# Gates and norms computed with tokens on partitions, the sample's query on TensorE, and a weight ring with other slots

**Profiler page.** How to read it: one execution, slowest core, us unless ns; L and a number is a source line. 1 busy time by engine, 2 the same in 40 slices (tenths; PEclk the granted TensorE clock), 3 DMA queues, 4 the chain that set the end, 5 groups by cost and what they waited for, 6 DMA issues and landing times.

```text
span 352.0 us, 7240 instructions; the slowest of 8 cores (343.3 to 352.0 us)
## 1 busy us (share of the span) xinstructions
PE 289.8 (82%) x2942; PEld 181.5 (52%) x2942; DVE 248.2 (71%) x385; ACT 106.1 (30%) x199; POOL 169.5 (48%) x213
## 2 busy tenths in 40 slices
PE   7897789878869997299999993899499987668773
PEld 7566268425665797146847952443266434123523
DVE  0729989999670376075519859689699999896694
ACT  2540283078758000000110530300211334323321
POOL 2467999400005999899899300001000176592800
PEclk9899969989969999659999997676879999999996
DMA  7994267153699999949330999999999999999951
GB/s 169 313 330 153 82 222 253 61 127 112 150 329 275 314 330 302 285 118 259 162 121 12 284 283 365 301 316 333 296 304 319 348 332 344 295 320 336 331 230 32
DMA packets 23929, 86.66 MB, mean 246 GB/s; under 512 B 2844, under 2 KB 3236, under 8 KB 23256
## 3 DMA queue, kind: packets, MB, share of 16 engines
q1 hardware_dynamic: 23464, 84.89, 76.3%
q0 software_dynamic: 288, 1.22, 1.0%
q10 hardware_dynamic: 144, 0.10, 0.2%
HBM read 84.71 MB, written 1.48 MB: 245 GB/s over the span
## 4 chain that ended last, share of the span: by engine, by line
PE 41%; DMA 23%; DVE 22%; ACT 7%; issue 6%; SPq 0%; DVEq 0%; ACTq 0%
DMA w<-wst 20%; PE ps L1284 15%; DVE ps L891 6%; PE ps L1468 4%; PE ps L1519 4%; DVE sample_sums L891 3%; DMA c_own_sample<-c_own 3%; PE ps L1335 3%; PE ps L1428 3%; PE ps L1336 2%; PE ps L1297 2%; ACT u_by_step L575 2%; DVE ps L1218 2%; DVE ps L889 1%; DVE u_own L915 1%
## 5 line engine op out<-in xcount | busy, mean ns | idle before, releaser
L1218 DVE SCALAR_TENSOR_TENSOR ps<-w,ffn_in_sample,ps 128x512 f32<-128x512 f32 (+1 forms) x72 | 51.2, 711 | 4.8 <-DVE ps L1218 0.5
L1284 PE MATMUL ps<-w,ffn_in 128*64 128x256 f32 (+1 forms) x384 | 45.8, 383 | 8.3 <-DMA w<-wst 8.0
L841 POOL TENSOR_TENSOR sample_down<-sample_down,sample_products 128x1024 f32<-128x1024 f32 x15 | 35.5, 2365 | 17.0 <-ACT sample_products L708 15.2
L891 DVE SCALAR_TENSOR_TENSOR ps<-w,h_own_and_samples,ps 128x1024 f32<-128x1024 f32 x30 | 38.6, 1287 | 6.6 <-DMA w<-wst 3.9
L1284 PEld LDWEIGHTS ps<-w,ffn_in 128*64 128x64 f32 x384 | 25.9, 143 | 27.6 <-DMA w<-wst 12.4
L421 POOL TENSOR_TENSOR tree_product<-s_states,abar_powers 128x896 f32<-128x896 f32 (+11 forms) x16 | 17.0, 1061 | 45.3 <-ACT s_states L613 44.1
L1284 PE MATMUL ps<-w,h_own_and_samples 128*64 128x512 f32 x128 | 30.9, 635 | 4.5 <-DMA w<-wst 2.4
L1284 PE MATMUL ps<-w,hidden 128*64 128x512 f32 x88 | 22.0, 607 | 6.3 <-DMA w<-wst 6.1
L708 ACT ACTIVATE sample_products<-w,hidden_sample 128x1024 f32<-128x1024 f32 x16 | 18.1, 1146 | 26.4 <-DVE hidden_sample L1232 16.4
L575 ACT COPY u_by_step<-u_before 32x224 f32<-32x224 f32 x32 | 18.9, 591 | 15.8 <-DVE u_own L915 15.1
L1335 PE MATMUL ps<-x_gained,w 128*128 128x257 f32 x64 | 22.1, 430 | 1.3 <-DMA w<-wst 1.2
(11 more groups left out here) (372 smaller groups left out, 573.8 us busy)
## 6 DMA issues: line engine op xcount, KB each, us to landing
w<-wst SPq DMA_DIRECT2D x140, 512.0 KB, 18.3
x_tokens<-xtok SPq DMA_DIRECT2D x1, 2048.0 KB, 15.8
x_features<-xt SPq DMA_DIRECT2D x3, 520.0 KB, 10.5
v_part_weights<-wv_part SPq DMA_DIRECT2D x1, 1024.0 KB, 14.5
c_own_sample<-c_own SPq DMA_DIRECT2D x1, 1024.0 KB, 11.5
c_part_samples<-c_part SPq DMA_DIRECT2D x1, 1024.0 KB, 7.0
out_cs<-c_part_samples POOLq DMA_DIRECT2D x1, 1024.0 KB, 11.1
x_features<-xt SPq DMA_DIRECT2D x2, 260.0 KB, 5.3
```

The source lines that it names most:

```text
L841: tt(down[:], down[:], PR[i % 2][:], ALU.add).then_inc(sample_added, 1)
L891: ins = stt(out if last_out is None else last_out, W[SLOT[n]][:], x, out, ALU.mult, ALU.add)
L1218: ins = stt(up_s[:, c % 2, int(which), 0:w] if k == KC - 1 else part, src, hfs[:, k:k + 1], part, ALU.mult, ALU.add)
L1284: last = mm(out[OWN * j:OWN * j + OWN, :], x, w[:, n * j:n * j + n], start=start, stop=stop)
```

**Old kernel.**

| what | value |
|---|---|
| time, median of three runs | 356.93 us (356.4 to 363.09) |
| profiled execution, its own time / span of the slowest core | 353.74 / 352.0 us |
| busy share PE, DVE, ACT, POOL | 82%, 71%, 30%, 48% |
| HBM read, mean rate | 84.71 MB, 245 GB/s over the span |
| chain that ended last: PE, DMA, DVE, ACT, issue | 41%, 23%, 22%, 7%, 6% |
| u projection, 257-column products (L1335), and 256-column ones (L1336) | x64, 22.1 us busy; x64, 20.9 us busy |

**Reference program.**

```python
h = rmsnorm(x, g_mix)
proj = h @ w_in + b_in                      # q, k, v, o, ig, fg, u, gates A and B
lf = log_sigmoid(fg)
b = cumsum(lf); dmat = b_t - b_s + ig_s     # causal, stabilised by a running max m
hA = mlstm(q, k, v, ig, lf, C0, n0, m0)     # matrix memory, new C, n, m
yA = (sigmoid(o) * rmsnorm(hA) * g_hn) @ w_a
yS = gelu(s5(u))                            # complex diagonal scan
yB = (yS * sigmoid(yS @ w_glu + b_glu)) @ w_b
x = x + (sigmoid(gA) * yA + sigmoid(gB) * yB) @ w_out
x = x + (silu(hf @ w_ff1) * (hf @ w_ff3)) @ w_ff2   # hf = rmsnorm(x, g_ffn)
```

**Change tried.** Gate logits are computed with tokens on the partitions (the tokens' tile is the stationary operand, 8 columns move), so that gates, log sigmoids and the offsets are [128, 4, 8] tiles; the running sums are products with a triangular tile; the rows come back by TensorE for the running max. The norms of tokens are made as columns too, and the bias of u is added in PSUM by a product with the square roots. The sample's row of Q is a product on TensorE in each Q unit, so VectorE takes no unit of u or Q. The product with the sample's own memory C is one row product ahead of the scores, its load comes right behind `xs_done`. Four more slots are in the ring from the start (11, not 7), seven K units go to slots used once, two slots wait for the scores and four for the K parts.

```diff
-AFTER_ROWS, AFTER_VALUES, AFTER_KEYS, AFTER_MEMORY, AFTER_S5, SLOTS_END = 7, 12, 14, 18, 22, 26
+AFTER_HEADS, AFTER_VALUES, AFTER_KEYS, AFTER_MEMORY, AFTER_S5, AFTER_X, SLOTS_END = 11, 12, 14, 18, 22, 26, 30
...
-JOINS = ((0, range(AFTER_ROWS)), (N_O + 2, range(AFTER_ROWS, AFTER_VALUES)), (AT_GA + 4, range(AFTER_KEYS, AFTER_MEMORY)),
-         (AT_V, range(AFTER_VALUES, AFTER_KEYS)), (N_FF, range(AFTER_MEMORY, AFTER_S5)), (N_FF + 8, range(AFTER_S5, SLOTS_END)))
+JOINS = ((0, range(AFTER_HEADS)), (N_GB + 3, range(AFTER_HEADS, AFTER_VALUES)), (AT_GA + 4, range(AFTER_VALUES, AFTER_KEYS)),
+         (AT_GA + 6, range(AFTER_KEYS, AFTER_MEMORY)), (N_FF, range(AFTER_MEMORY, AFTER_S5)), (N_FF + 8, range(AFTER_S5, AFTER_X)))
+ONCE = {**{N_KT + i: AFTER_X + i for i in range(4)}, **{N_KT + 4 + i: AFTER_MEMORY + i for i in range(3)}}
...
-BY_DVE = [n for n in range(N_UNITS) if n not in AT_U and n not in BY_ACT]
+BY_DVE = [n for n in range(N_KT, N_UNITS) if n not in BY_ACT]
...
-                elif SLOT[n] == AFTER_ROWS:
-                    sp.wait_ge(small_made, SMALLS)
-                elif SLOT[n] == AFTER_VALUES - 1:
+                if SLOT[n] == AFTER_X:
+                    sp.wait_ge(sq_ready, KC)
+                    sp.wait_ge(h_own_ready, 1)
+                elif n == N_GB + 3:
                     sp.wait_ge(gt_done, H)
-                elif SLOT[n] == AFTER_VALUES:
-                    sp.wait_ge(qc_done, 1)
-                elif SLOT[n] == AFTER_KEYS:
-                    sp.wait_ge(k8_done, 1)
-                elif SLOT[n] == AFTER_MEMORY:
+                elif n == AT_GA + 4:
+                    sp.wait_ge(sc_done, 2)
+                elif n == AT_GA + 6:
+                    sp.wait_ge(k_done, 1)
+                elif n == N_FF:
...
-            for n in range(N_O, N_GB):
+            for n in range(N_O, N_GB + 3):
                 load(n)
+            sp.wait_ge(unit_used, N_KT + 7)
+            sp.wait_ge(sample_taken, 1 + BY_DVE.index(N_KT + 6))
             sp.dma_start(WK[:], wk_part).then_inc(part_in, 16)
             sp.dma_start(WV[:], wv_part).then_inc(part_in, 16)
             sp.dma_start(bk_row[:], row_p[0:1, ROW["b_k_part"][0]:ROW["b_k_part"][1]].broadcast_to([P, P])).then_inc(part_in, 16)
-            for n in range(N_GB, N_GB + 4):
-                load(n)
+            load(N_GB + 3)
...
             sp.wait_ge(xs_done, PAIRS)
+            sp.dma_start(C_OWN[:], c_own).then_inc(c_in, 16)
             sp.dma_start(XT[:], xtok).then_inc(xtok_in, 16)
             in_pairs(gB, bias_gates[1][0:OWN, :], ab_in)
             in_pairs(gA, bias_gates[2][0:OWN, :], ab_in)
-            for n in range(N_GB + 4, AT_GA + 4):
-                load(n)
...
-            sp.wait_ge(sc_done, 2)
-            sp.dma_start(C_OWN[:], c_own).then_inc(c_in, 16)
-            for n in range(AT_GA + 4, N_A + 4):
+            for n in range(N_GB + 4, N_A + 4):
                 load(n)
             sp.wait_ge(unit_used, AT_V + KC)
             sp.dma_start(C_PART[:], c_part).then_inc(cpart_in, 16)
...
-                a, valid = (4, 0)[c % 2], cv("valid")
+                a = (4, 0)[c % 2]
                 dve.wait_ge(unit_used, AT_U[c] + 1)
-                own.add(tt(u_raw[:, 0:U_HALF], ps[:, a, 0:U_HALF], rb[:, 0:U_HALF], ALU.mult))
-                own.do(tt(u_raw[:, U_HALF:], ps[:, a + 1, 0:PAST + T - U_HALF], rb[:, U_HALF:PAST + T], ALU.mult))
-                own.add(stt(uP[:, c, :], u_raw[:, 0:PAST], cv("b_u")[:, c:c + 1], valid, ALU.add, ALU.mult))
-                ts(uO[:, c, :], u_raw[:, PAST:], cv("b_u")[:, c:c + 1], None, ALU.add).then_inc(u_ready, 1)
-
-            dve.wait_ge(row_mms, 1)
-            bg = cv("b_gate")
-            for dst, r in ((ig, 0), (fg, 32)):
-                a, b = slice(r, r + H), slice(OWN + r, OWN + r + H)
-                own.add(tt(dst[:, 0:SEQ], ps[a, 2, :], rb[a, 0:SEQ], ALU.mult))
-                own.add(tt(dst[:, SEQ:SLOTS], ps[a, 3, 0:NS], rb[a, SEQ:SLOTS], ALU.mult))
-                own.add(tt(lf[:, 0:SEQ], ps[b, 2, :], rb[b, 0:SEQ], ALU.mult))
-                own.do(tt(lf[:, SEQ:SLOTS], ps[b, 3, 0:NS], rb[b, SEQ:SLOTS], ALU.mult))
-                own.do(stt(dst[:], lf[:], bg[a, :], dst[:], ALU.add, ALU.add))
-            stt(ab[:], fg[:], -1.0, fg[:], ALU.mult, ALU.min).then_inc(gate_rows, 1)
-            dve.wait_ge(col_in, 32)
+                own.add(tt(uP[:, c, :], ps[:, a, 0:PAST], rbv[:], ALU.mult))
+                tt(uO[:, c, :], ps[:, a + 1, 0:T], rbo[:, 0:T], ALU.mult).then_inc(u_ready, 1)
...
+            own.do(tt(rbv[:], ps[:, 6, 0:PAST], cv("valid"), ALU.mult))
             take_u(0)
...
-            matvec(AT_Q, range(0, 2), h_s)
+            own.add(ts(mn[:], fgc, 0.0, None, ALU.min))
+            own.add(ts(lf8, fg8, 0.0, None, ALU.min))
+            own.do(ts(tvc[:], validc, -1.0, FAR, ALU.add, ALU.mult))
...
+            tt(lfc[:, :, H:], lfc[:, :, 0:H], over_heads(validc), ALU.mult).then_inc(gate_cols, 1)
             take_u(1)
-            matvec(AT_Q, range(2, 8), h_s)
-            dve.wait_ge(row_mms, 2)
-            dve.tensor_copy(rcol[:], ps[:, 3, 100:104]).then_inc(gate_rows, 1)
-            dve.wait_ge(gate_rows, 2)
-            tt(diag[:], bc(ident, 1, [P, KC, P]), bc(hO[:, :, OWN], 2, [P, KC, P]), ALU.mult).then_inc(diag_ready, 1)
+            dve.wait_ge(rows_done, 1)
+            own.do(dve.tensor_copy(cx[:], ps[:, 7, 16:16 + 2 * H + SC * 2 * H]))
...
-            take_u(3)
...
+            dve.wait_ge(hb_ready, 1)
             dve.wait_ge(qb_done, 1)
             dve.tensor_copy(QB[:], ps[:, 4, 0:H * OWN]).then_inc(qb_ready, 1)
-            dve.wait_ge(hb_ready, 1)
-            keys(range(0, 2))
-            own.add(tt(gv[:], ig[:, 0:SEQ], call[:], ALU.subtract))
-            own.do(tt(one4[:, 0:1], call[:, SEQ - 1:SEQ], cum[:, SEQ - 1:SEQ], ALU.subtract))
...
                 mm(ps[:, 7, 0:P], ones[:], ones[:], start=True, stop=True)
 
             def gates(k):
-                r = OWN * (k % 2)
-                mm(ps[r:r + 36, 2, :], WG[:, k, :], XG[:, k, 0:SEQ], start=k < 2, stop=k >= KC - 2)
-                return mm(ps[r:r + 36, 3, 0:NS], WG[:, k, :], XG[:, k, SEQ:SLOTS], start=k < 2, stop=k >= KC - 2)
+                for i in range(SC):
+                    for q in range(0, P, OWN):
+                        mm(ps[q:q + OWN, 2, 2 * H * i:2 * H * i + 2 * H], XG[:, k, P * i + q:P * i + q + OWN], W8[:, k, :],
+                           start=k == 0 and i == 0, stop=k == KC - 1, skip_group_check=True)
+                return mm(ps[0:36, 3, 0:NS], WG[:, k, :], XG[:, k, SEQ:SLOTS], start=k == 0, stop=k == KC - 1)
...
-                mm(ps[:, a, 0:U_HALF], w[:, P * k:P * k + P], XG[:, k, 0:U_HALF], start=k == 0, stop=k == KC - 1)
-                return mm(ps[:, a + 1, 0:PAST + T - U_HALF], w[:, P * k:P * k + P], XG[:, k, U_HALF:PAST + T], start=k == 0, stop=k == KC - 1)
-
...
+                mm(ps[:, a, 0:PAST], w[:, P * k:P * k + P], XG[:, k, 0:PAST], start=k == 0, stop=False)
+                mm(ps[:, a + 1, 0:T], w[:, P * k:P * k + P], XG[:, k, PAST:PAST + T], start=k == 0, stop=False)
+
+            def bias_u(a, c):
+
+                mm(ps[:, a, 0:PAST], dbu[:, c, :], SQ[:, 0:PAST], start=False, stop=True)
+                mm(ps[:, a + 1, 0:T], dbu[:, c, :], SQ[:, PAST:PAST + T], start=False, stop=True).then_inc(unit_used, 1)
...
-            dense(2, own_h)
-            pe.wait_ge(rb_ready, 1)
+
+            def query(k):
+                w = unit()
+                halves(ps[:, 2, :], HALF, own_h(k), w, k == 0, k == KC - 1)
+                for g in range(H):
+                    last = mm(ps[32 * g:32 * g + 32, 3, 0:DH], hO[:, k, OWN:T].broadcast_to([P, 32]), w[:, DH * g:DH * g + DH], start=k == 0, stop=k == KC - 1)
+                last.then_inc(unit_used, 1)
+
+            query(0)
+            query(1)
+            pe.wait_ge(gate_cols, 1)
             for i in range(SC):
-                last = spread(3, 100 + i, rb[0:1, P * i:P * i + P], ones[0:1, 0:1])
-            last.then_inc(row_mms, 1)
+                mm(ps[:, 7, 16:16 + 2 * H], ones[:], lfc[:, i, :], start=i == 0, stop=i == SC - 1)
+            cum = ps[:, 7, 24:24 + SC * 2 * H].rearrange("p (i g) -> p i g", i=SC)
+            mm(cum, UT[:], lfc[:], start=True, stop=False, skip_group_check=True)
+            for i in range(1, SC):
+                last = mm(cum[:, i:], ones[:], lfc[:, 0:SC - i], start=False, stop=i == SC - 1, skip_group_check=True)
+            last.then_inc(rows_done, 1)
+            for k in range(2, 6):
+                query(k)
...
+            for i in range(SC):
+                mm(ps[0:H, 6, P * i:P * i + P], av[:, i, :], ident, start=True, stop=True)
+                mm(ps[32:32 + H, 6, P * i:P * i + P], gv[:, i, :], ident, start=True, stop=True)
+            mm(ps[0:H, 7, P:2 * P], cx[:, 2 * H + 2 * H * (SC - 1) + H:2 * H + 2 * H * SC], ident, start=True, stop=True)
+            for i in range(SC):
```

(137 more changed lines are left out.)

173 lines of the change are left out of this document (93 added, 80 removed).

**Forecast.** VectorE and TensorE by turns were to bound the chain to the S5 states, full DMA weight loads from about 200 to 340 us. 356.9 - 1 (to the states) - 8 (scores to gate B) = 348 us, range 336 to 358.

**Effect.** Run time went up by 1.3%.

The changed kernel took 360.49 us (median of four runs, 359.78 to 361.75) against 356.66 us before: ratio 1.0133, 95% interval 1.0081 to 1.0184. It is slower by 1.3%, and outside the range of 336 to 358 us. The profiled execution took 361.75 us. Times are medians of all executions of a kernel, ratios leave out those in which one die ran over 1% longer than the other at a lower clock or which lay over 1.5% above the kernel's fastest.

What follows compares the result with a forecast made beforehand.

Steps and rivals of the forecast that it cites:

- the first term of the sum: Start to the end of the S5 states: 0 to 5 us shorter, likeliest 1.
- the gates' new form: TensorE before the S5 states end: gates by many small products and weight loads add 0 to 5 us.
- the end of the waits: TensorE before the S5 states end: a slow clock after waits was set against the added work, without its own size.
- the added work: TensorE before the S5 states end: Q row, u's bias, broadcasts, gates and 65-column products, over 15 us, set against idle time.
- products of few columns: TensorE before the S5 states end: 65-column products may be bound by their weight loads, up to 3 us.
- The second term: Between scores and gate B: 9 us back from earlier load and fewer products, less 1 us for the row product.
- VectorE's relief: VectorE before 90 us: loses about 30 us of Q matvecs, reciprocal, u tiles and rows; little becomes time.
- The slots that came early: DMA at 60 to 70 us: four extra slots and seven used once fill the gap, but alone only move it.
- The way named for a slower end: Before the states: over 15 us of TensorE work falls on the chain, small products starve, row product waits for C; end 365 us.

**Why the prediction was wrong.**

The prediction was 348 us, from the 356.9 us of before less 1 us up to the end of the S5 states and less 8 us between there and gate B; measured were 360.5 us, outside its range of 336 to 358 us.

**The main cause of the measured time is TensorE's clock between 15 and 43 us on one core.** The gates' logits are now 16 instructions of 8 moving columns for each of eight feature tiles, set between the wide products of u. On the slowest core the granted clock was 0.50 (1.2 GHz, not 2.4) from 15.4 to 42.7 us, 27 us in all, with TensorE busy 10.00 of 10 us in the windows from 20 to 40 us, and 13.6 us of full-clock work were lost. With the narrow instructions of six tiles replaced by one product of 512 columns each, in the same place and with the same time on TensorE (1.10 us for two tiles, 1.08 in the narrow form), the kernel took 352.42 us, and ten executions of ten stayed below 354.3. With the same instructions left out it took 350.35 us. The changed kernel beside the first of these took 356.33 us at best and 361.4, 364.8 and 379.1 us in its other executions. Both replacements leave six tiles' sums out of the logits. That is what the runs show: without the narrow form of these products no profiled core stayed at half clock for more than 7 us before 45 us. They do not show that it alone holds the clock for the whole stretch: on the slowest core the last of these products ended at 25.8 us, and the clock came back 17 us later, behind other small products of the change (1 to 4 moving columns, up to 37.5 us) and 5 us of wide ones. Those small products are in both runs just named and let no core fall there. What they add once the clock is down was not tried.

**The step that failed is the first term of the sum**, "the stage up to the S5 states gets 0 to 5 us shorter, likeliest 1". It got 15.6 us longer on the slowest core (the states ended at 124.4 us, before at 108.7) and 1.3 us longer on the earliest core, one with a full clock (110.1). On the median core it got 3.9 us longer (112.7, before 108.8). Two errors are in it, of unlike size. The large one, 14.3 us (124.4 less 110.1), is the clock: I priced the gates' new form at 0 to 5 us of work and asked only how long the instructions take, not whether they hold the clock; I even booked the end of the waits as a gain in clock. The small one, 2.3 us on that core (1 us shorter was forecast, 1.3 longer came), is that idle time would cover all of the added work. It covered most of it: a step of u, one feature tile's part of a u tile, took 0.975 us, before 0.865 (3.5 us in all), the bias of u 0.98 us for each of four tiles, and a core with a full clock still lost only 1.3 to 2.6 us. With u's products again of 257 and 256 columns two cores with one short fall ended the states 2.0 and 3.6 us earlier. That products of few columns can cost time of their own was in the forecast, as work; the price came as clock.

**The metric is the slowest of eight cores, and the prediction summed one core.** Seven cores ended between 343.6 and 350.5 us, and the dies' medians fell from 348.5 and 347.2 us to 347.8 and 346.3. A fault that meets one core or a few in an execution, and others the next time, turns a small gain into a loss.

**The second term held.** From the end of the states to gate B the forecast was 8 us less; it was 8.7 less on the slowest core (44.3 to 35.5) and 6.7 less on the median core (42.0 to 35.3). The 6.5 us of issue, the wait for the sample's memory and the hundred small products went, as read from the profile before.

**VectorE's relief brought little, as forecast.** It was sized at 30 us; the busy time fell by 21.7 on the slowest core (248.2 to 226.5). The slots that came early moved the hole in the DMA (share 0.18 at 60 to 70 us before, 0.00 at 80 to 90 us after), as forecast; that this shortened nothing was read from the waits and not tried by itself. After gate B 1 us was lost, which was not tracked down.

**The way named for a slower end met the size by luck.** It put over 15 us on the chain before the states and the end at 365 us; 15.6 us came on the slowest core and 360.5 us in all. But it gave as reasons the added work, small products that starve for instructions, and a row product that waits for the sample's memory. In the slow stretch the timeline has no such wait: the instructions follow each other, each taking up to twice as long. The row product took 1.0 us and waited for nothing. The reason given would have sent one to look in the wrong place.

The Trainium skill, page "TensorE: Matmul & The Clock Gate", Part 1, says that a hardware monitor sets the clock by how busy TensorE has been lately, and that the moment varies from run to run. The traces agree with the second part: the core that is last is another one in each execution. On the first, a busy share of 10.00 of 10 us did not bring the clock back here. With all narrow instructions in one burst of 4.3 us, which took the kernel to 362.1 us, a core that had been at full clock fell right behind them although TensorE was never idle in them: the next wide product took 1.86 us instead of 0.97.

**What to carry to other kernels.**

When a change turns one wide product into many narrow ones, ask what it does to the clock, not only how long it takes. Look at the granted clock right behind the narrow products, and whether a wait stands ahead of them from which the clock has to come back. Read the granted clock of every core, not the busy share of one, and compare the median core with the slowest: if only the slowest moved, look for something that meets one core at a time. Filling the wait ahead of the narrow work with wide products (of 128 columns) helped in half of ten executions (351.4 to 353.4 us) and not in the others (356.8 us and more); keeping the wide form for six of eight tiles held in all ten (350.6 to 354.2 us). No run kept the wide form with the sums of all tiles in the logits, so what the rest of the change is worth then was not measured.

**What the runs showed that was not expected.**

- A core stayed at 0.5 of its clock for 27 us with TensorE busy all the time, and came back 5 us into a row of 448-column products. Another, in a second execution, came back after 20.6 us, in products of one column behind 5 us of wide ones.
- Six of eight cores fell within or right behind a 4.3 us burst of 8-column products with no idle time in it. One of them had waited 1.83 us for x ahead of it. With six of the eight tiles' narrow products left out, four cores waited 1.40 to 1.97 us in the same place, and none fell.
- The wide and the narrow form of the gates take the same time on TensorE (1.10 and 1.08 us for two tiles), so by duration alone they can't be told apart.
- Some VectorE operations on 128x16 elements took far longer than elsewhere: one took 4.42 us and one 1.89 us on the slowest core, while GpSimd was busy 9.84 of 10 us (0.91 or 0.17 us and 0.16 or 0.17 us on the other cores). They lay where TensorE had other work; the cause was not tried.
- With u again in products of 257 and 256 columns the kernel took 368.4 us: in the profiled execution four cores, two on each die, ran at 0.81 of the clock for long stretches, and all four executions had two or more cores at a mean clock of 0.87 or less. So had 9 of 13 of the kernel before, which splits u so too, but only 2 of 38 of the kernels with products of 448 and 65 columns. The cause was not tried.
